# Conditioning applied to transposed tokens, with shift and scale as columns

**Profiler page.** One profiled execution on the slowest core, in us unless ns is written; L12 is line 12 of the kernel. 1 busy time (PEld: TensorE's weight loads), 2 busy tenths in 40 slices (PEclk: granted clock), 3 DMA queues, 4 the chain that ended last, 5 costly groups with the idle time before them and its releaser, 6 DMA issues. The chain is left out here.

```text
span 2009.1 us, 17726 instructions
## 1 busy us (share of the span) xinstructions
PE 1552.9 (77%) x6307; PEld 1021.2 (51%) x6307; DVE 1162.4 (58%) x2090; ACT 623.8 (31%) x969; POOL 544.6 (27%) x541
## 2 busy tenths in 40 slices
PE   6899989965957677766677738675999795379997
PEld 1445467643823233322233313553998674359985
DVE  2433246734736775777776758594674436356743
ACT  2588252210121222112224321102443332534432
POOL 0100000000547777777777773000000000000000
PEclk8799997877978788888788869788899996679998
DMA  9022323402779999999999997103455530044551
GB/s 340 2 84 84 126 84 136 158 29 78 248 267 371 406 409 406 408 401 407 343 410 409 387 361 270 53 0 125 150 187 189 190 124 8 1 145 132 185 193 58
DMA packets 155998, 420.19 MB, mean 209 GB/s; under 512 B 19100, under 2 KB 19964, under 8 KB 155912
## 3 DMA queue, kind: packets, MB, share of 16 engines
q0 software_dynamic: 73728, 268.47, 34.5%
q1 hardware_dynamic: 71576, 140.84, 20.7%
q10 hardware_dynamic: 10608, 9.77, 1.5%
HBM read 417.98 MB, written 1.05 MB: 209 GB/s over the span
## 5 line engine op out<-in xcount | busy, mean ns | idle before, releaser
L639 PE MATMUL bank<-arena 128*128 128x512 f32 (+7 forms) x1768 | 476.8, 443 | 166.5 <-ACT arena L1363 96.1
L639 PEld LDWEIGHTS bank<-arena 128*128 128x128 f32 (+2 forms) x1768 | 295.1, 220 | 352.9 <-issue 212.9
L639 PE MATMUL bank<-ring,arena 128*128 128x512 f32 x736 | 338.4, 620 | 115.7 <-ACT arena L1363 79.6
L639 PEld LDWEIGHTS bank<-ring,arena 128*128 128x128 f32 x736 | 145.8, 200 | 303.4 <-issue 239.6
L620 POOL DMA_INDIRECT arena<-in_peer_u,arena x144 | 161.1, 1119 | 487.1 <-DVE arena L2067 443.0
L1658 DVE TENSOR_TENSOR w_split<-ring,w_split 128x2048 fp32r<-128x2048 f32 (+1 forms) x78 | 175.1, 2245 | 183.9 <-ACT w_split L1520 183.1
L1658 DVE TENSOR_TENSOR arena<-arena 128x512 f32<-128x512 f32 (+9 forms) x307 | 219.3, 730 | 94.1 <-ACT arena L1245 39.7
L2077 DVE SCALAR_TENSOR_TENSOR arena<-arena 128x1024 f32<-128x1024 f32 x144 | 175.0, 1225 | 82.4 <-DMA arena<-in_peer_u,arena 78.6
L1520 ACT ACTIVATE w_split<-ring 128x2048 fp32r<-128x2048 f32 (+1 forms) x78 | 146.5, 1878 | 189.0 <-PE bank L639 183.2
L639 PE MATMUL bank<-x_high,w_split 128*128 128x256 f32 x1024 | 187.4, 286 | 3.7 <-DVE x_low L1658 3.7
L639 PE MATMUL bank<-arena,ring 128*128 128x256 f32 (+1 forms) x608 | 172.2, 445 | 6.6 <-ACT arena L1199 2.1
(11 more groups left out here) (240 smaller groups left out, 1381.5 us busy)
## 6 DMA issues: line engine op xcount, KB each, us to landing
ring<-in_mlp_w SPq DMA_DIRECT2D x64, 1024.0 KB, 5.4
ring<-in_w_ada SPq DMA_DIRECT2D x24, 1024.0 KB, 7.5
ring<-in_w_in SPq DMA_DIRECT2D x16, 1024.0 KB, 7.6
ring<-in_peer_w_query SPq DMA_DIRECT2D x8, 1024.0 KB, 6.2
ring<-in_att_w_in SPq DMA_DIRECT2D x8, 1024.0 KB, 5.2
ring<-in_w_out SPq DMA_DIRECT2D x4, 1024.0 KB, 6.2
arena<-in_norm_g ACTq DMA_DIRECT2D x8, 512.0 KB, 4.6
ring<-in_att_w_out SPq DMA_DIRECT2D x4, 1024.0 KB, 5.0
```

The lines of the kernel that those rows point to most:

```text
L639: return nc.tensor.matmul(o, lhsT, rhs, start=first, stop=last)
```

**Old kernel.**

| what | value |
|---|---|
| median of 3 runs | 2008.26 us (2006.26 to 2014.43) |
| the profiled execution, its own time | 2011.19 us |
| its span in the profile | 2009.1 us |
| mean granted clock of TensorE | 0.858 |
| PE (TensorE matmul) busy | 1552.9 us, 77% |
| DVE (VectorE) busy | 1162.4 us, 58% |
| ACT (ScalarE) busy | 623.8 us, 31% |
| POOL (GpSimd) busy | 544.6 us, 27% |

**Computes.**

```python
m_l = jax.nn.silu(c) @ w_ada[i] + b_ada[i]
m_c = jax.nn.silu(c_ctx) @ w_ada[i] + b_ada[i]
sh1_l, sc1_l, g1_l, sh2_l, sc2_l, g2_l = [t[:, None, :] for t in jnp.split(m_l, 6, axis=-1)]
sh1_c, sc1_c, g1_c, sh2_c, sc2_c, g2_c = jnp.split(m_c, 6, axis=-1)
u_l = modulate(x, sh1_l, sc1_l) @ w_in[i]      # layer norm without gain, * (1 + sc) + sh
u_c = modulate(xc, sh1_c, sc1_c) @ w_in[i]
```

**Change tried.** Shift and scale of the first modulation are no longer spread. `pe_ada_cols` turns each summed row into columns (feature on the partition) by products with two columns, and adds the bias by a one-row product of two columns. VectorE normalizes the tokens only; TensorE transposes them unmodulated, between the row products; VectorE copies all eight transposed banks to `hT`. ScalarE (odd feature blocks) and VectorE (even ones) then scale and shift `hT` in place, with scale and shift as per-partition scalars. For rows 4 to 11 the bias product moves from the spread into the row products. The bank that holds the columns is left out of the rotation until they are read.

```diff
-        for n in range(4):
-            alloc(f"ada{n}", 1)
-            if n:
-                alloc(f"adab{n - 1}", 2)
-        alloc("adab3", 2)
-        alloc("T_in", 8)
+        alloc("cols", 1)
+        not_cols = [b for b in range(BANKS) if b != bank_of[-1]]
+        for name, n in [("ada0", 1), ("ada1", 1), ("T_in", 8), ("ada2", 1), ("ada3", 1)]:
+            alloc(name, n, not_cols)
...
-            for n in range(5):
-                if n < 4:
-                    pe_ada_rows(pe, n)
-                if n:
-                    pe_ada_spread(pe, n - 1)
+            pe_ada_rows(pe, 0)
+            pe_ada_rows(pe, 1)
+            pe_ada_cols(pe, 0)
+            pe_transpose(pe, "in", h_in, 2)
+            pe_ada_rows(pe, 2)
+            pe_ada_cols(pe, 1)
+            pe_transpose(pe, "in", h_in, 4, 2)
+            pe_ada_rows(pe, 3)
+            pe_ada_cols(pe, 2)
+            pe_ada_cols(pe, 3)
...
+            if n >= 4:
+                pe.wait_ge(load_b[n % 4], 16 * (n // 4 + 1))
+                last = nc.tensor.matmul(ps(job)[0:32, :], ones[0:1, 0:32], b_rows[1][:, n % 4, :],
+                                        start=False, stop=True, tile_position=(0, 0))
             last.then_inc(full(job), 1)
 
+        def pe_ada_cols(pe, n):
+
+            if n == 0:
+                wait_bank_free(pe, jobs["cols"])
+            wait_read_out(pe, jobs[f"ada{n}"])
+            pe.wait_ge(load_b[n], 16)
+            for c in range(4):
+                o, cc = ps(jobs["cols"])[:, 8 * n + 2 * c:8 * n + 2 * c + 2], slice(c * P, (c + 1) * P)
+                mm(o, m_rows[0][:, n % 2, cc], select[:, :, 0], True, False)
+                last = mm(o, b_rows[0][:, n, cc], ones[0:1, 0:2], False, True)
+            last.then_inc(full(jobs["cols"]) if n == 3 else cols_used, 1)
...
+            for n in range(4):
+                act_ada_rows(act, n)
+            wait_bank_full(act, jobs["cols"])
+            columns = ps(jobs["cols"])[:, 0:32].rearrange("p (s k w) -> p s k w", s=2, w=2)
+            step(act, "act", act.activation(mod_cols[:, 0], columns[:, 0], ACT.Copy))
+            read_out(act, act.activation(mod_cols[:, 1], columns[:, 1], ACT.Identity, bias=ones[:, 0:1]), jobs["cols"])
+            for j in range(8):
+                wait_read_out(act, jobs["T_in"] + j)
+            for k in range(1, KC, 2):
+                for w in range(2):
+                    h = hT[:, k, L * (1 - w):L * (2 - w)]
+                    ins = act.activation(h, h, ACT.Identity, bias=mod_cols[:, 0, k, w:w + 1], scale=mod_cols[:, 1, k, w:w + 1])
+                    if w == 0:
+                        step(act, "act", ins)
+                mark(act, ins, odd_modulated)
...
-            def modulated(i):
-                w = 1 if i < 2 else 0
-                do(normalized(h_in[:, i, :], toks[i], i))
-                do(tt(h_in[:, i, :], h_in[:, i, :], mod1[:, 2 + w, :], ALU.mult))
-                mark(dve, tt(h_in[:, i, :], h_in[:, i, :], mod1[:, w, :], ALU.add), tok_ready)
...
+            for i in range(4):
+                mark(dve, normalized(h_in[:, i, :], toks[i], i), tok_ready)
+            for j in range(8):
+                t, g = divmod(j, 2)
+                wait_bank_full(dve, jobs["T_in"] + j)
+                read_out(dve, dve.tensor_copy(hT[:, 4 * g:4 * g + 4, t * P:(t + 1) * P],
+                                              ps(jobs["T_in"] + j)[:, :].rearrange("p (k t) -> p k t", k=4)), jobs["T_in"] + j)
+            wait_read_out(dve, jobs["cols"])
+            for k in range(0, KC, 2):
+                for w in range(2):
+                    h = hT[:, k, L * (1 - w):L * (2 - w)]
+                    ins = dve.tensor_scalar(h, h, mod_cols[:, 1, k, w:w + 1], mod_cols[:, 0, k, w:w + 1], ALU.mult, ALU.add)
+                    if w == 0:
+                        do(ins)
+                mark(dve, ins, even_modulated)
```

More of the change, by code:

```diff
@@ L146, in build @@
         mods = carve(2048, 4, D)
-        mod1 = carve(6144, 4, D)
         val = carve(6144, 4, D)
@@ L268, in build @@
         c_silu = sem("c_silu")
+        cols_used = sem("cols_used")
+        even_modulated = sem("even_modulated")
+        odd_modulated = sem("odd_modulated")
         var_ready = sem("var_ready")
@@ L476, in build @@
         lb_t = small[:, 576:584]
+        mod_cols = small[:, 848:880].rearrange("p (s k w) -> p s k w", s=2, w=2)
         S5 = {n: small[:, 16 * i:16 * i + 16] for i, n in enumerate(
@@ L557, in _ @@
                     b = ada_at[n]
-                    if b >= 4:
-                        wait_bank_full(sp, jobs[f"adab{b - 4}"] + (1 if b - 4 < 4 else 0))
+                    if b == 7:
+                        wait_bank_full(sp, jobs["cols"])
+                    elif b >= 4 and b < 7:
+                        sp.wait_ge(cols_used, b - 3)
+                    elif b >= 8:
+                        wait_bank_full(sp, jobs[f"adab{b - 4}"])
                     if b == 4:
@@ L599, in _ @@
             ins.then_inc(consts, 1)
-            for j in range(4, 8):
-                wait_read_out(pool, jobs["T_in"] + j)
+            pool.wait_ge(even_modulated, KC // 2)
+            pool.wait_ge(odd_modulated, KC // 2)
             for k in range(KC):
@@ L665, in pe_token, with pe_transpose @@
                 last.then_inc(full(job0 + i), 1)
-        def pe_transpose(pe, name, tiles, n_tiles):
-            for t in range(n_tiles):
+        def pe_transpose(pe, name, tiles, n_tiles, first=0):
+            for t in range(first, n_tiles):
                 if name == "atto":
@@ L710, in pe_ada_rows @@
                                         wtile(tile_no[f"ada{n}"] + k // HALF)[:, k % HALF, :],
-                                        start=k < 4, stop=k >= 4, tile_position=(0, 32 * c))
-            last.then_inc(full(job), 1)
+                                        start=k < 4, stop=k >= 4 and (c > 0 or n < 4), tile_position=(0, 32 * c))
+            if n >= 4:
+                pe.wait_ge(load_b[n % 4], 16 * (n // 4 + 1))
+                last = nc.tensor.matmul(ps(job)[0:32, :], ones[0:1, 0:32], b_rows[1][:, n % 4, :],
+                                        start=False, stop=True, tile_position=(0, 0))
+            last.then_inc(full(job), 1)
+        def pe_ada_cols(pe, n):
[8 more added lines that the diff above has]
+            last.then_inc(full(jobs["cols"]) if n == 3 else cols_used, 1)
         def pe_ada_spread(pe, n):
             wait_read_out(pe, jobs[f"ada{n}"])
[L717 to L722, removed]
+            job = jobs[f"adab{n}"]
+            wait_bank_free(pe, job)
+            mm(ps(job)[:, :], select[:, 0, :], m_rows[1][:, n % 2, :], True, True).then_inc(full(job), 1)
         def pe_project(pe):
-            pe_transpose(pe, "in", h_in, 4)
             job = jobs["lb"]
@@ L730, in pe_project @@
             nc.tensor.transpose(ps(job)[:, 8:12], bgk_raw[0:4, :], ident[0:4, 0:4]).then_inc(full(job), 1)
-            wait_transposed(pe, "in", 0, 4)
+            pe.wait_ge(even_modulated, KC // 2)
+            pe.wait_ge(odd_modulated, KC // 2)
             every = lambda k: hT[:, k, :]
@@ L1131, in act_ada_rows @@
             wait_bank_full(act, job)
-            if n >= 2 and n != 4 and n != 5:
-                wait_bank_full(act, jobs[f"adab{n - 2}"] + (1 if n - 2 < 4 else 0))
+            if n in (2, 3):
+                act.wait_ge(cols_used, n - 1)
+            elif n >= 6:
+                wait_bank_full(act, jobs[f"adab{n - 2}"])
             read_out(act, act.activation(m_rows[n >= 4][:, n % 2, :], ps(job)[:, :], ACT.Copy), job)
@@ L1137, in act_ada_spread @@
             s, c = n // 2, slice((n % 2) * WIDE, (n % 2 + 1) * WIDE)
[L1138 to L1146, removed]
+            job = jobs[f"adab{n}"]
+            wait_bank_full(act, job)
+            dst = mods[:, s - 2, c]
+            if s == 4:
+                ins = act.activation(dst, ps(job)[:, :], ACT.Identity, bias=ones[:, 0:1])
+            else:
+                ins = act.activation(dst, ps(job)[:, :], ACT.Copy)
+            read_out(act, ins, job)
         def act_ada(act):
@@ L1705, in _ @@
             invert_std("ln_in")
-            def modulated(i):
-                w = 1 if i < 2 else 0
-                do(normalized(h_in[:, i, :], toks[i], i))
-                do(tt(h_in[:, i, :], h_in[:, i, :], mod1[:, 2 + w, :], ALU.mult))
-                mark(dve, tt(h_in[:, i, :], h_in[:, i, :], mod1[:, w, :], ALU.add), tok_ready)
-            for n in range(4):
-                for w in range(2):
-                    wait_read_out(dve, jobs[f"adab{n}"] + w)
-            for i in range(4):
-                modulated(i)
+            for i in range(4):
[7 more added lines that the diff above has]
+            for k in range(0, KC, 2):
+                for w in range(2):
+                    h = hT[:, k, L * (1 - w):L * (2 - w)]
[3 more added lines that the diff above has]
+                mark(dve, ins, even_modulated)
             job = jobs["lb"]
```

**Forecast.** A serial chain, not engine throughput, was taken to bound the head; 16 to 20 us of TensorE work, about 1 us hand-over and 3.4 us modulation start the projection near 47, some 22 us sooner: 1986 us, range 1978 to 1996.

**Outcome.** The kernel now needs 1.3% less time.

| | before | changed kernel |
|---|---|---|
| median of 20 runs | 2011.72 us | 1987.79 us |
| ratio, 95% interval | | 0.9865 (0.9842 to 0.9888) |
| the profiled execution, its own time | 2011.19 us | 1987.2 us |
| its span | 2009.1 us | 1985.2 us |
| mean granted clock of TensorE | 0.858 | 0.865 |

The ratio is worth 27 us (0.0135 times 2011.72), between 22.5 and 31.8. The ratios here leave out executions that lie more than 1.5% above the fastest of their kernel, 6 of the changed kernel's 20 (1998 to 2017 us) and none of before; the plain means over all 20 differ by 19.3 us (12.7 to 25.9), the medians by 23.9.

The account below looks back on a forecast made before the run.

Parts of the forecast that it names:

- The chain: Head before the first projection: serial spreads, normalizing and transposes bound it; without spreads, normalizing ends near 27 us.
- The price of the new work on TensorE: Head after 24.06 us: row products, 32 transposes and 32 two-column products take about 16 to 20 us.
- The modulation: Between transposes and first projection: eight serial ScalarE passes over 256 columns, 0.38 us each plus gaps, 3.4 us.
- The gain reaches the end: Behind the first projection: everything waits for it and weights are no limit, so some 22 us should reach the end.
- The moved bias costs nothing: Later conditioning rows: bias products only move from spread to row, at no cost.
- The way to slower: First 128 projection products: clock stays at half, about 110 us instead of 56.82, total about 2018 us; slower 0.02.

**Why the prediction was right in its sum, and which terms missed.**

The main cause of the faster time is that the input projections start 19.4 us sooner, at 50.81 in place of 70.17 us, and that nothing behind them takes this back. Shown by a pair of kernels alike but for that start, both with the bias of the later rows (4 to 11) left in the spread: with the start held at 70.50 us by repeated passes on VectorE the kernel took 2012.13 us (ratio to before 0.9983, interval 0.9959 to 1.0006), with the early start 1993.48 us (0.9898, interval 0.9858 to 0.9939). The ratio of the whole change, 0.9865, is worth more than that start, 27 us, but it is taken from 14 of 20 executions; the mean over all 20 gains 19.3 us, and with the whole change and the start held at 71.55 us the mean of 12 executions lay 0.8 us above before.

- *The chain.* The prediction said that no engine's throughput but a serial chain (spreads on TensorE, then three VectorE passes per token tile, then transposes) bounds the head, and that taking the spreads out frees normalizing, which would end near 27 us. It did, at 27.1. Freeing the normalizing alone, in the kernel before, brought a ratio of 0.9972 (interval 0.9946 to 0.9998) and a start 6.1 us sooner, 2.4 of it by a higher granted clock: the spreads and the scaling and shifting passes had to leave the chain too.
- *The price of the new work on TensorE.* Forecast 16 to 20 us behind 24.06; it ended at 45.0, 20.9 us later. The two sets of row products took 2.74 and 1.92 us (priced at 3.64 each at the lower clock level), the 32 transposes 6.4 us (priced at 7.9). The mis-sized term was the 32 two-column products that turn rows into columns. Each was bounded by a transposed block, 0.25 us at the lower level (0.50); it took 0.52 there, in the kernel that makes them twice, and 0.31 from start to start in the changed kernel, where the granted clock was 0.98 to 1.00 over them: 9.9 us. The rows show why: the trace lists each such product as x2, two instructions with a weight load each, and a transposed block as one; the prediction counted the spreads by instructions (16 and 16) and these by products (32). The weight loads are busy 0.30 of the 0.31 us, and a one-row weight takes as long (0.29) as a 128-row one. The Trainium skill, in "TensorE: Matmul & The Clock Gate", section "LDWEIGHTS (loading the stationary operand)", says that a weight load is priced by its columns and not by its rows; by that rule the bias products are no cheaper than the sums, and the trace agrees.
- *The modulation.* Forecast 3.4 us for eight ScalarE passes at 0.42; they took 5.03, or 0.63 from start to start and 0.60 each. These read scale and bias per partition; the priced pass (0.38 us, no such operands) did not. In the changed kernel's trace, passes of this shape within SBUF take 0.42 us with no such operand, 0.51 with one and 0.60 with two. The Trainium skill, in "ScalarE: Activation LUTs", section "What ACT_TABLE_LOAD costs", adds about 93 ns for each per-partition operand; an estimate from that page is 0.585 us for such a pass over 256 columns, and the trace's 0.60 lies near it. With both terms the start came at 50.8 us, not at 47, inside the forecast 40 to 52 and with 19.4 us of gain, not 22.
- *The gain reaches the end.* It did: the two traces stay 18.9 us apart from 75 to 265 us of the time of before, and the early start was worth 18.7 us at the end in the pair of kernels above.
- *The moved bias costs nothing.* For rows 4 to 11 the bias product moved from the spread into the row products, which was forecast as free. This step failed. Counted by its products it is right (0.97 us in a row, 1.05 in a spread, at full clock). But these products run inside the score stage, which computes the scores inside each chunk, and that stage's clock did not stay the same. The kernel before with the moved bias alone took 1.0086 and 1.0114 times its time (intervals above 1.005 both), and two profiled executions of that one program had score stages of 159.70 and 184.89 us at granted clocks of 0.78 and 0.66. In the changed kernel's profiled execution the same stage took 153.50 us at 0.82, 5.9 us less than before, which is why the span fell by 23.9 us and not by 19.4. That the forecast of 1986 us met 1987.79 was thus partly luck: the lead at the start was smaller than forecast, and a stage for which no change was forecast made it up.
- *The way to slower.* The prediction feared a half clock through the first 128 projection products. They took 57.23 us at a clock of 0.96, against 56.82 before. A slow clock did strike, but in the score stage, and in kernels with the moved bias: with the moved bias alone (184.89 us at 0.66 in one of two profiled executions), and with the two-column products made twice (2029.41 us, score stage 178.70 us at 0.68).

What stays open is which property of the moved bias lets the score stage's clock differ from one execution to the next. That its products are narrower (32 output rows and not 128) is only a difference that one can point at; no run isolated it. Nor is it settled whether the changed kernel would be faster or slower with the bias left in the spread. Two sets of executions of that kernel gave ratios of 0.9893 and 0.9898, against 0.9865 with overlapping intervals, and mean gains of 21.3 and 21.4 us against 19.3 over all executions; its ten executions took 1978 to 1998 us, the changed kernel's twenty 1967 to 2017.

**What to carry to other kernels.**

Where vectors that arrive late stand ahead of a transpose, look whether they can be applied behind it as per-partition scalars: the early data then runs up to that point alone, and spreading over partitions falls away. Price thin products by their weight loads, one for each instruction that the trace lists, and not by their columns; price scaled ScalarE passes by a row that has the same operands. When a change touches products of a long TensorE stage, compare stage length times granted clock before crediting it with time, and profile more than one execution.

**What the runs showed of the hardware.**

Thin products follow each other at the pace of their weight loads: 0.31 us from start to start for a two-column product whose two loads are busy 0.29 or 0.30. In the changed kernel's trace these are the weight loads (PEld) of one bias product (one row) and of one two-column sum (128 rows):

```profile
43.95 0.29 PEld L644 LDWEIGHTS bank<-ones,arena 1*128 1x128 f32 x2
44.26 0.30 PEld L644 LDWEIGHTS bank<-select,arena 128*128 128x128 f32 x2
```

Each operand per partition goes with about 0.09 us more in a ScalarE pass over 256 columns. In the changed kernel L1523 has none, L1265 a bias, L1190 a scale and a bias; their functions differ (gelu, exponential, identity), which no run separates. The figures behind the bar are the busy time in us and the mean of one pass in ns:

```profile
L1190 ACT ACTIVATE arena<-arena,small 128x256 f32<-128x256 f32 x8 | 4.8, 600 | 0.3
L1265 ACT ACTIVATE arena<-arena,small 128x256 f32<-128x256 f32 x12 | 6.1, 507 | 0.4
L1523 ACT ACTIVATE arena<-arena 128x256 f32<-128x256 f32 x4 | 1.7, 416 | 54.2 <-DVE arena L2222 54.2
```

The length of the score stage (the scores inside each chunk, with the row products of the later conditioning between them) follows TensorE's granted clock. With the bias of rows 4 to 11 in the spread, it took 165.95, 165.98, 165.97 and 166.03 us in four executions of three kernels whose stages began up to 19 us apart, and 159.37 us in the kernel before. With that bias in the rows it took 153.50, 154.28, 159.70, 178.70 and 184.89 us. Length times clock is 121 to 128 us in all of them.

TensorE can be held at the lower of its two levels (0.50 of full speed, 1.2 GHz) while the profile shows it busy throughout. These are stretches of the execution of 2040.42 us of the kernel before with the moved bias alone:

```profile
325.00:350.00 25.00, 25.00 (x102) 15.02 (x94) 15.29 (x20) 3.96 (x3) 0.00 (x0) 0.50 0.24 85
350.00:375.00 25.00, 25.00 (x98) 17.49 (x98) 14.86 (x19) 5.60 (x6) 0.00 (x0) 0.50 0.36 119
375.00:400.00 25.00, 25.00 (x107) 18.98 (x106) 12.11 (x15) 6.45 (x4) 0.00 (x0) 0.50 0.37 134
400.00:425.00 25.00, 25.00 (x111) 19.08 (x110) 11.42 (x13) 1.20 (x2) 0.00 (x0) 0.50 0.24 84
```

In its timeline 64 products of 64 columns take 13.15 us there:

```profile
332.07 13.15 PE L639 MATMUL bank<-arena 128*128 128x64 f32 x64
345.15 3.64 PE L709 MATMUL bank<-ring,small 128*32 128x512 f32 x16
```

The changed kernel does the like in 7.00 us at the full level:

```profile
323.35 7.00 PE L644 MATMUL bank<-arena 128*128 128x64 f32 x64
330.28 1.92 PE L719 MATMUL bank<-ring,small 128*32 128x512 f32 x16
```
